# A chunked RWKV-7 scan: transposed scores, 32x32 turns on VectorE, and three products with the fp16 inverse whose remainder stays in PSUM

## The edit

The scores are computed transposed: the factor that was the stationary operand is now the moving one, so one spread-out factor (`bd_a`) serves both score products and `bd_b` goes. The first level's blocks are masked from the fp16 copy of N and turned by VectorE's 32x32 transpose in SBUF, where TensorE turned a float32 matrix through PSUM. The correction of the inverse goes. Instead the right-hand side X stays in PSUM (`pch`) as a remainder: it is rounded to bf16 (`take_r`), multiplied by the fp16 inverse (`apply_t`), the result rounded to bf16 (`take_d`) and multiplied by N in two fp16 parts onto the remainder (`apply_a`); this is done twice, and a third product ends it, whose sum with the two before is `sa`. These rounds stand in the slots of the next tile's levels. The scores and `rs` share one PSUM bank (two banks each before), and the products with the inverse have one (`pt`). The slots of all units are assigned anew.

```diff
-        bd_a, bd_b = (sb(f"bd_{n}", [P, NB, 2, P]) for n in "ab")
...
-        n_low = sb("n_low", [P, NH, P], F16)
-        ufin = sb("ufin", [P, NH, P])
+        n_low = [sb(f"n_low{i}", [P, NH, P], F16) for i in range(2)]
+        lev1 = sb("lev1", [P, P], F16)
         tok = sb("tok", [P, 3, D])
-        xs, sa = sb("xs", [P, D]), sb("sa", [P, D])
-
-        res = sa[:, :].bitcast(F16).rearrange("p (h c) -> p h c", c=P)
+        sa = sb("sa", [P, D])
+        rb, d, dsum = sb("rb", [P, D], BF16), [sb(f"d{i}", [P, D], BF16) for i in range(2)], sb("dsum", [P, D])
...
-        psc, pm, pu, pch = ([bank(f"{n}{i}") for i in range(2)] for n in ("psc", "pm", "pu", "pch"))
-
-
-        fac_loaded, dec_loaded = ([sem(f"{n}_loaded{i}") for i in range(2)] for n in ("fac", "dec"))
-        bd_loaded, full_loaded = sem("bd_loaded"), sem("full_loaded")
+        psc, pt = bank("psc"), bank("pt")
+        pm, pu, pch = ([bank(f"{n}{i}") for i in range(2)] for n in ("pm", "pu", "pch"))
...
-        SA_SLOTS, P_SLOTS, V_SLOTS = (0, 2), (3, 7), (9, 23)
-        FULL_RS, FULL_SA, FULL_O, FULL_P = (0, 8), (8, 10), (12, 16), (17, 20)
-
-        SCORE_SLOTS, FULL_SCORES, TURN_SLOTS = (2, 4, 6, 8, 10, 12, 14, 16), (2, 3, 6, 7, 10, 11, 14, 15), (18, 24)
-
-
-        rooms = [a[:, :, :, :].rearrange("p j e t -> p (j e t)")[:, i * D:(i + 1) * D] for a in (bd_a, bd_b) for i in range(2)]
-        rooms += [a[:, :, :].rearrange("p j t -> p (j t)") for a in (fac_k, fac_a[1 - T % 2], sc[:, 0, 0:HH, :], sc[:, 0, HH:NH, :])]
+        ROUNDS = 3
+
+
+        def psc_order(s):
+
+            t = s - 1
+            c = t - 1
+            scores = [("score", j) for j in range(NB)] if t < T else []
+            rs = [("rs", j) for j in range(NB)] if c >= PRE else []
+            if scores and rs:
+                return [x for pair in zip(rs, scores) for x in pair]
+            return rs + scores
...
             def scores(t, j):
                 if j == 0:
-                    pe.wait_ge(fac_loaded[t % 2], 16 * (t // 2 + 1))
-                    pe.wait_ge(bd_loaded, 80 * (t + 1))
-
-                    wait(pe, cor_ready, (t - 1) * 4)
-                wait(pe, sc_taken, t * NB + j - 1)
-                out = psc[j % 2]
-                nc.tensor.matmul(out[:, 0:2 * P], fac_a[t % 2][:, j, :], bd_b[:, j, :, :].rearrange("p e t -> p (e t)"),
-                                 start=True, stop=True)
-                nc.tensor.matmul(out[:, 2 * P:4 * P], fac_k[:, j, :], bd_a[:, j, :, :].rearrange("p e t -> p (e t)"),
-                                 start=True, stop=True).then_inc(sc_filled, 1)
-
-            def turn(t, q):
-                pe.wait_ge(nega_ready, t * 4 + (q + 1))
-
-                pe.wait_ge(sc_taken, t * NB + NB)
-                wait(pe, turn_taken, t * 4 + (q - 1) if q >= 2 else 0)
-                for i in range(4):
-                    last = nc.tensor.transpose(psc[q % 2][:, i * P:(i + 1) * P], sc[:, 0, 4 * q + i, :], m["ident"])
-                last.then_inc(turn_filled, 1)
+                    pe.wait_ge(scored_loaded, 64 * (t + 1))
+                wait(pe, psc_taken, scored(t, j) - 1)
+                apart = bd_a[:, j, :, :].rearrange("p e t -> p (e t)")
+                nc.tensor.matmul(psc[:, 0:2 * P], fac_b[:, j, :], apart, start=True, stop=True)
+                nc.tensor.matmul(psc[:, 2 * P:4 * P], fac_k[:, j, :], apart, start=True, stop=True).then_inc(psc_filled, 1)
+
+            def rs(c, j):
+                if j == 0:
+                    pe.wait_ge(full_loaded, 80 * nth(c))
+                wait(pe, psc_taken, rs_done(c, j) - 1)
+                apart = bd_r[:, j, :, :].rearrange("p e t -> p (e t)")
+                nc.tensor.matmul(psc[:, 0:2 * P], fac_br[:, j, :], apart, start=True, stop=True)
+                nc.tensor.matmul(psc[:, 2 * P:4 * P], fac_kr[:, j, :], apart, start=True, stop=True).then_inc(psc_filled, 1)
...
-            def correct(t, fill):
-
-                done = levels_before(t) + len(levels(t))
-                banks = (pm[0], pu[0], pm[1], pu[1])
-                for q in range(4):
-                    pe.wait_ge(tu_taken[q // 2], done)
-                    pe.wait_ge(low_ready, t * 4 + (q + 1))
-                    for i in range(4):
-                        h = 4 * q + i
-                        out = banks[q][:, i * P:(i + 1) * P]
-                        nc.tensor.matmul(out, na[t % 2][:, h, :], tu[t % 2][:, h, 1, :], start=True, stop=False)
-                        last = nc.tensor.matmul(out, n_low[:, h, :], tu[t % 2][:, h, 1, :], start=False, stop=True)
-                    last.then_inc(res_filled, 1)
-                if t < T:
-
-                    pe.wait_ge(turn_taken, (t + 2) * 4)
-                for q in range(4):
-                    fill(q)
-                    pe.wait_ge(res_ready, t * 4 + (q + 1))
-                    if q >= 2:
-                        pe.wait_ge(cor_ready, t * 4 + (q - 1))
-                    for i in range(4):
-                        h = 4 * q + i
-                        last = nc.tensor.matmul(psc[q % 2][:, i * P:(i + 1) * P], tu[t % 2][:, h, 0, :], res[:, h, :], start=True, stop=True)
-                    last.then_inc(cor_filled, 1)
-
-            def add_heads(c, j, parts):
+            def apply_t(c, i, g):
+
+                if i == 0:
+                    pe.wait_ge(tu_taken[g], levels_before(c) + len(levels(c)))
+                pe.wait_ge(r_ready, round_of(c, i, g))
+                done = round_of(c, i, g) - 1
+                if done:
+                    of, r = divmod(done - 1, 2 * ROUNDS)
+                    if r < 2 * (ROUNDS - 1):
+                        pe.wait_ge(d_ready, step_of(of, *divmod(r, 2)))
+                    else:
+                        pe.wait_ge(sa_ready, of * 2 + r % 2 + 1)
+                for h in range(g * HH, (g + 1) * HH):
+                    last = nc.tensor.matmul(pt[:, head_cols(h)], tu[c % 2][:, h, 0, :], rb[:, h * HD:(h + 1) * HD], start=True, stop=True)
+                last.then_inc(t_filled, 1)
+
+            def apply_a(c, i, g):
+
+                pe.wait_ge(d_ready, step_of(c, i, g))
+                if i == 0:
+                    pe.wait_ge(low_ready, c * 4 + 2 * g + 2)
+                for h in range(g * HH, (g + 1) * HH):
+                    cols = slice(h * HD, (h + 1) * HD)
+                    nc.tensor.matmul(pch[g][:, head_cols(h)], na[c % 2][:, h, :], d[i][:, cols], start=False, stop=False, skip_group_check=True)
+                    last = nc.tensor.matmul(pch[g][:, head_cols(h)], n_low[c % 2][:, h, :], d[i][:, cols], start=False, stop=True, skip_group_check=True)
+                last.then_inc(a_filled, 1)
...
-                if part == "sa":
-                    if first:
-                        pe.wait_ge(x_ready, c * 2 + 2)
-                        pe.wait_ge(cor_ready, c * 4 + 4)
-                        if full(c):
-                            pe.wait_ge(rs_taken, nth(c) * NB)
-                    for h in (2 * j, 2 * j + 1):
-                        last = nc.tensor.matmul(pch[h // 8][:, (h % 8) * HD:(h % 8 + 1) * HD], ufin[0:k, h, :],
-                                                xs[0:k, h * HD:(h + 1) * HD], start=True, stop=True)
-                    if final:
-                        last.then_inc(sa_filled, 1)
...
             def plan(t):
+                c = t - 1
                 slots = [[] for _ in range(len(LEVELS) * FILLS)]
-                def spread(units, first, end):
+                def put(first, per, units):
                     for i, unit in enumerate(units):
-                        slots[first + i * (end - first) // len(units)].append(unit)
-
-                def links(part):
-                    return [(chain, t - 1, part, j) for j in range(NB)]
-
-                if t > 0 and full(t - 1):
-                    for part, at in (("rs", FULL_RS), ("sa", FULL_SA), ("o", FULL_O), ("p", FULL_P)):
-                        spread(links(part), *at)
-                elif t > 0:
-                    spread(links("sa"), *SA_SLOTS)
-                    spread(links("p"), *P_SLOTS)
-                if t < T:
+                        slots[first + i // per].append(unit)
+
+                if c >= 0:
+                    for i in range(ROUNDS):
+                        put(4 * i, 1, [(apply_t, c, i, g) for g in range(2)])
+                        if i < ROUNDS - 1:
+                            put(4 * i + 2, 1, [(apply_a, c, i, g) for g in range(2)])
+                if c >= PRE:
                     for j in range(NB):
-                        slots[FULL_SCORES[j] if t > 0 and full(t - 1) else SCORE_SLOTS[j]].append((scores, t + 1, j))
-                    spread([(turn, t + 1, q) for q in range(4)], *TURN_SLOTS)
+                        slots[2 * j].append((rs, c, j))
+                        if t < T:
+                            slots[2 * j + 1].append((scores, t + 1, j))
+                    put(15, 2, [(out_o, c, j) for j in range(NB)])
```

(192 more changed lines are left out.)

346 lines of the change are left out of this document (151 added, 195 removed).

## The program it belongs to

```python
def step(S, inp):
    r_t, w_t, k_t, v_t, kk_t, a_t = inp
    sa = jnp.einsum('bhvk,bhk->bhv', S, -kk_t)
    S = (S * w_t[:, :, None, :] + sa[..., None] * (kk_t * a_t)[:, :, None, :]
         + v_t[..., None] * k_t[:, :, None, :])
    return S, jnp.einsum('bhvk,bhk->bhv', S, r_t)

s_fin, o = lax.scan(step, wkv0, (r, decay, k, v, kk, a))   # 2048 prompt steps, 16 heads of 64; 16 steps of a sample
```

## The kernel as it stood

| what | us |
|---|---|
| measured time, median of 3 (lowest to highest) | 2143.91 (2141.84 to 2146.74) |
| span of the profiled execution, slowest core (fastest) | 2144.7 (2119.6) |
| busy TensorE matmul | 1850.3 (86%) |
| busy TensorE weight load | 1348.2 (63%) |
| busy VectorE | 1243.2 (58%) |
| busy ScalarE | 906.4 (42%) |
| busy GpSimd | 601.1 (28%) |

### Its profile

The page is one execution under the profiler, slowest core; times in us unless marked ns, Lnnn a source line. Parts: engine busy times, 40 slices in busy tenths (PEclk is TensorE's granted clock), DMA queues, the critical chain, the costliest instruction groups (busy, mean ns, idle before and its releaser), DMA issues. The chain is left out here.

```text
span 2144.7 us, 34427 instructions; the slowest of 8 cores (2119.6 to 2144.7 us)
## 1 busy us (share of the span) xinstructions
PE 1850.3 (86%) x13668; PEld 1348.2 (63%) x13668; DVE 1243.2 (58%) x1985; ACT 906.4 (42%) x1513; POOL 601.1 (28%) x425
## 2 busy tenths in 40 slices
PE   6888898899679499999999999888888599589788
PEld 4555565555345377778777777787777355377544
DVE  6988788877585555565556655645514442245342
ACT  5776676655352244443344444422202232344231
POOL 4444444433244332233223232213201032100010
PEclk8988888899889799999999999998865799698789
DMA  5423222255561622333333322425223620532141
GB/s 168 153 104 114 99 107 104 105 198 173 178 234 70 138 70 71 93 76 71 80 80 74 86 70 61 103 72 138 86 87 108 224 76 20 169 107 69 36 156 34
DMA packets 171675, 228.50 MB, mean 107 GB/s; under 512 B 55942, under 2 KB 96678, under 8 KB 171516
## 3 DMA queue, kind: packets, MB, share of 16 engines
q1 hardware_dynamic: 171516, 226.29, 35.4%
HBM read 164.38 MB, written 61.88 MB: 105 GB/s over the span
## 5 line engine op out<-in xcount | busy, mean ns | idle before, releaser
L1522 ACT CAST a_tu<-a_pm 128x512 f16<-128x512 f32 x198 | 116.8, 590 | 339.7 <-PE a_pu L1347 339.7
L1657 DVE TENSOR_TENSOR a_sc<-a_psc,masks 128x512 f32<-128x512 f32 x136 | 92.3, 689 | 184.7 <-PE a_psc L1307 178.2
L1601 POOL TENSOR_TENSOR a_sc<-a_sc,masks 128x512 f32<-128x512 f32 x68 | 99.4, 1462 | 334.4 <-DVE a_sc L1657 334.4
L756 PE MATMUL a_pk<-a_wk,a_mix_high 128*128 128x512 f32 x272 | 156.5, 575 | 0.0
L1696 DVE TENSOR_TENSOR a_mp<-a_pm,masks 128x512 f16<-128x512 f32 x198 | 129.9, 683 | 45.8 <-PE a_pm L1335 45.6
L1345 PE MATMUL a_pm<-a_tu,a_mp 128*128 128x64 f16 x1584 | 121.6, 194 | 19.5 <-DVE a_mp L1696 18.4
L1345 PEld LDWEIGHTS a_pm<-a_tu,a_mp 128*128 128x128 f16 x1584 | 108.4, 99 | 32.7 <-DVE a_mp L1696 31.4
L1347 PE MATMUL a_pu<-a_mp,a_tu 128*128 128x64 f16 x1584 | 121.1, 194 | 0.0
L1522 ACT CAST a_tu<-a_pu 128x512 f16<-128x512 f32 x198 | 118.5, 598 | 0.0
L1864 POOL TENSOR_TENSOR out_z<-out_z,out_par 128x1024 f32<-128x1024 f32 x7 | 16.6, 2369 | 353.2 <-DVE out_z L1859 353.2
L1453 PE MATMUL a_pch<-wv,a_mix_high 128*128 128x512 f32 x208 | 107.7, 518 | 7.6 <-issue 7.0
(11 more groups left out here) (352 smaller groups left out, 5388.4 us busy)
## 6 DMA issues: line engine op xcount, KB each, us to landing
factors<-a_stage SPq DMA_DIRECT2D x110, 256.0 KB, 2.3
a_wr<-in_a_w_in SPq DMA_DIRECT2D x8, 2048.0 KB, 8.9
a_xs<-in_x_tiles SPq DMA_DIRECT2D x21, 516.0 KB, 4.1
tok_b<-a_bh SPq DMA_DIRECT2D x34, 256.0 KB, 2.1
tok_k<-a_kh SPq DMA_DIRECT2D x34, 256.0 KB, 2.1
a_fac_a<-factors SPq DMA_DIRECT2D x17, 512.0 KB, 4.2
a_bd_b<-factors SPq DMA_DIRECT2D x34, 256.0 KB, 4.5
a_fac_k<-factors SPq DMA_DIRECT2D x17, 512.0 KB, 6.6
```

What stands on the lines that cost most here:

```text
L756: nc.tensor.matmul(out, high[:, j, :], w_high[:, j, cols], start=(j == 0), stop=False)
L1522: last = nc.scalar.copy(half_cols(tu[t % 2][:, group[g], i, :], b, i), src)
L1601: nc.gpsimd.tensor_tensor(a, a, m["ident"].unsqueeze(1).to_broadcast([P, 4, P]), ALU.subtract).then_inc(nega_ready, 1)
L1657: nc.vector.tensor_tensor(sc[:, 0:2 + t % 2:1 + t % 2, 2 * j:2 * j + 2, :], psc[j % 2][:, :].rearrange("p (i e c) -> p i e c", i=2, e=2), ...
```

## On the chip

New time over old: 1.0909, so slower.

The changed kernel took 2344.82 us (median; 2330.22 to 2351.59) against 2145.32 us: the ratio is 1.0909, with a 95% interval of 1.0874 to 1.0944 (the quotient of the two medians, 1.0930, lies inside it). It is some 200 us slower, where 36 us less were forecast.

A forecast was written before the change was run, and what follows sets the result against it. It took TensorE's issue to bound the main steps: about 2 us less a step, 26 us over thirteen, plus 10 us in the last four, 36 us less. It predicted 2108 us, 8 times in 10 between 2066 and 2152.

The forecast's parts named there:

- 4.4 us of products and drains: Main steps of the scan: TensorE has 3.4 us less to issue, and drains of about 1 us go.
- the last steps gain another 10 us: Last four steps, TensorE busy 41.8 of 50 at clock 0.82: perhaps 10 us less, held down by sixteen units in one bank.
- the first one: Thirteen main steps: TensorE, busy 47.9 of 50 us at full clock, sets a step's cost by what it must issue.
- The sum: Whole kernel: about 2 us less in each of thirteen main steps, 26 us, plus 10 us in the last four: 36 us less.
- 3.4 us of products: TensorE in a main step: 6.8 us of turns and products go, 3.4 us of fp16 products come, 3.4 us less.
- 1 us of drains: TensorE in a main step: the drains around residual and correction go, about 1 us by estimate.
- lose eight evictions and gain sixteen turns: VectorE in a main step: sixteen 32x32 turns come and eight evictions of 0.69 us go.
- The price of the single bank: Main step: scores lose their second bank, so units wait for a 0.69 us eviction that queues behind others; 2.5 us a step.
- The rival of the prediction: Main steps: single banks make VectorE's queue the pace, TensorE stalls 5 to 6 us, clock 0.9; 2165 us; slower 0.18.
- 6.8 us a step: TensorE in a main step: sixteen turns 1.7 us, 48 fp16 products about 3 us, sixteen float32 products 2.1 us go.

## Looking back

### Why the prediction was wrong

It said that a main step costs what TensorE has to issue, that the change takes about 4.4 us of products and drains from it, that the single score bank gives 2.5 us of that back, and that the last steps gain another 10 us, 36 us in all. The kernel took 200 us more. The main cause is that VectorE had to wait at the head of its queue for late x rows, once in each main step, and TensorE behind it: 129.6 us in twelve main steps.

- **The step that failed is the first one.** That TensorE's issue bounds a step was read from the kernel before, where it was busy 47.9 of 50 us, and was carried over to a kernel in which the loads and VectorE's queue had been reordered. The sum put at nothing a pair of moves that is part of the change: the load of the next tile's x rows went behind six other loads and two waits of the queue, and the mixing that needs these rows went a step ahead, in VectorE's queue in front of the level evictions. VectorE took its instructions in order: it evicted at 921.21 us a product that TensorE had finished by 909, after the rows had landed at 913.6 and were mixed. So VectorE stood 133.1 us in 13 waits, and TensorE 135.2 us in 16, of which 129.6 us in the twelve main steps. With only the load put back the kernel took 2194.37 us, 150.5 us less, and this wait of the main steps was 7.1 us; with only the mixing put back it took 2213.7 us.
- **A second queue order cost 59 us.** VectorE's two sums of the first two products (2.35 us together, in front of the eviction that TensorE's next product needed) held TensorE for 3.6 us in a step. Moved into idle time of VectorE, with the x load put back as well, they brought the kernel from 2194.37 to 2135.48 us; this kernel, with both orders mended, is the mended kernel below.
- **What TensorE saves came out near the forecast, by terms that miss in both directions.** In the mended kernel a main step takes 43.9 us against 48.1, so 4.2 us less, where 4.4 us were forecast before the price of the bank, and 2 us with it. But the forecast was 3.4 us of products and 1 us of drains. TensorE's busy time fell by 4.7 us a step ((551.1 - 494.2) / 12), and its idle time did not fall: it rose from 2.1 to 2.7 us a step ((576.8 - 551.1) / 12 and (526.8 - 494.2) / 12). That the sum is near is in part luck.
- **VectorE got no lighter.** The prediction let it lose eight evictions and gain sixteen turns. By the two kernels twelve evictions go (four of turned blocks, four of the residual, four of the correction), and eight instructions come for the rounds (four roundings, two sums, two for `sa`). Over the twelve main steps VectorE was busy 339.0 us before and 339.2 us in the mended kernel.
- **The price of the single bank was too high.** The prediction put it at 2.5 us a step. In the mended kernel TensorE waited for that bank 9.8 us in 39 waits over the twelve main steps, 0.8 us a step. Putting the score units in every second slot took this to 3.5 us, but raised the wait for the level evictions from 7.0 to 25.1 us and made a step 0.9 us longer. What a second score bank would do was not tried; the changed kernel already uses eight banks.
- **The start of the scan lost 22 us that were not in the sum, to the bank, the clock and the place of the mixing.** There eight score units run alone. They were evicted 0.9 to 1.0 us apart before, at a granted clock of 1.00, and 2.86 us apart after, with one bank and TensorE at its lower clock (0.50). Timelines of VectorE, the kernel before and the one with only the x load put back:

```profile
720.97 0.69 DVE L1657 TENSOR_TENSOR a_sc<-a_psc,masks 128x512 f32<-128x512 f32 x1 [0.17 <-PE a_psc L1307]
722.02 0.69 DVE L1657 TENSOR_TENSOR a_sc<-a_psc,masks 128x512 f32<-128x512 f32 x1 [0.36 <-PE a_psc L1307]
```

```profile
725.86 0.69 DVE L1652 TENSOR_TENSOR a_sc<-a_psc,masks 128x512 f32<-128x512 f32 x1 [2.17 <-PE a_psc L1321]
728.72 0.69 DVE L1652 TENSOR_TENSOR a_sc<-a_psc,masks 128x512 f32<-128x512 f32 x1 [2.17 <-PE a_psc L1321]
```

  The clock and the bank can be told apart by the first two units of the kernel before, which still ran at a granted clock of 0.53, with two banks:

```profile
716.52 1.19 PE L1305 MATMUL a_psc<-a_bd_b,a_fac_a 128*128 128x256 f32 x2 [21.16 <-DMA a_bd_a<-factors]
...
718.36 1.06 PE L1305 MATMUL a_psc<-a_bd_b,a_fac_a 128*128 128x256 f32 x2
```

  They start 1.84 us apart. So of the 1.9 us that a unit lost, by estimate 0.9 are the clock and 1.0 the bank; why the clock rose behind the first two units before and stayed low after the change was not tested. From VectorE's first copy of the identity to the first low part of the mixed rows on GpSimd, from which the twelve main steps are counted, it took 33.3 us before (708.4 to 741.7) and 55.2 us in the changed kernel (720.4 to 775.6), 21.9 us more. The eight evictions took 20.7 us from first start to last end (731.8 to 752.5), where they had taken 7.9 us: 12.8 us. Another 8.9 us is the first tile's mixing with its wait (3.22 and 5.75 us), which now stands ahead of the first blocks of the inverse, so that TensorE has nothing to do; with the mixing put back, the first level product came 35.2 us behind that copy, against 43.7 us in the changed kernel and 21.6 us before. The other 12.0 us of the later start lie ahead of that copy and were not traced to the change; over the eight cores the first low part came at 734.5 to 749.7 us before and at 754.8 to 775.6 us after, so a part of them is the spread of the cores.
- **The last steps lost where a gain of 10 us was forecast.** They took 25.3 us more in the changed kernel, and still 9.6 us more in the mended kernel (359.5 against 349.9). TensorE's product with the state waits for the load of the token values there, 24.0 us in three waits, and before the change it did so once for 5.7 us. That load is issued behind the state product, which now stands directly ahead. This is read from the traces; no run undid it.
- **The rival of the prediction had the right engine, the wrong cause and the wrong size.** It let the single banks make VectorE's queue the pace of every level, with stalls of 5 to 6 us a step and a clock of 0.9, for 2165 us. TensorE stood 15.0 us a step in the changed kernel ((720.2 - 540.0) / 12) at a clock of 0.87, up to 12.2 us of it at once behind the mixing and 3.6 us behind the two sums, and 0.8 us a step for the score bank.
- **The clock made each stall dearer.** In the changed kernel the granted clock fell to 0.65 and 0.50 while TensorE stood 11.5 us, and it was still 0.50 and 0.65 in the two windows of 4 us in which TensorE took up its work; the 6634 products of twelve steps were busy 540.0 us there, 514.3 us with the load put back, and 494.2 us in the mended kernel. So up to 45.8 us of the loss is the same work at the lower clock level, 1.2 GHz. The Trainium skill, "TensorE: Matmul & The Clock Gate", Part 1, says that TensorE goes back to 1.2 GHz when it idles; the traces agree.

The mended kernel at 0.9951 (0.9921 to 0.9981) times the kernel before shows what the arithmetic of the change is worth here: about 10 us, since the start (29.0 us later) and the last steps (9.6 us) take back most of the 50 us that the twelve main steps gain (576.8 to 526.8).

### What to carry to other kernels

When a change gives instructions new places, price the places too: for each engine that works in order, ask of every moved instruction what it waits for, when that is issued, and who stands behind it. A busy share of 96% in the old kernel is no bound for the new one once a load or a helper engine's work has moved. Look first for the one wait at the head of a queue that recurs in each step; here one load's place was worth 150 us, more than all the products that the change removed (6.8 us a step by the prediction's count, 88 us in thirteen steps).

### What the runs showed of the hardware

- With the x load put back and the two sums where they were, a wait of 3.64 us of TensorE was followed by a 4 us window with a granted clock of 0.57, and by fp16 products 0.053 us apart where they had been 0.030; with the wait cut to 1.37 us by moving the sums, the clock stayed at 1.00. So 2.3 us less waiting gave 3.8 us a step (47.7 to 43.9).
- The mixing of the x rows, eight pieces of 128x128 float32 with two inputs in SBUF, took 343 ns a piece in the kernel before (median) and 782 ns in the changed one, where it ran beside GpSimd's subtractions from 915.46 on; the longest took 1247 ns. With the x load put back the median was 348 ns again; with the score units in every second slot on top of that it was 783 ns. The Trainium skill, "SBUF — State Buffer", section "SBUF: two separate sides", says that a VectorE instruction with two SBUF inputs and a GpSimd instruction that reads SBUF exclude each other for a whole instruction; the traces agree, as these pieces stretch and GpSimd's 1.27 us subtraction of scores took 1.64 us beside a sum.
- VectorE's 32x32 turns of a 128x128 fp16 tile are cheap, in the changed kernel:

```profile
L1673 DVE STREAM_TRANSPOSE a_tu<-a_tu 128x128 f16<-128x128 f16 x272 | 56.6, 272 | 0.1
```

```profile
923.08 1.65 DVE L1673 STREAM_TRANSPOSE a_tu<-a_tu 128x128 f16<-128x128 f16 x8
```

  Eight in 1.65 us are 0.21 us each. The Trainium skill, "VectorE: DVE Perf Modes", section "The three transpose paths", gives 311 ns for a 128x128 bf16 tile; the measurement is lower, also by the duration of one (272 ns). No wait of any engine ended with a turn in that trace.
